# A decoder block on eight cores: the norms taken by tokens, squares summed on VectorE alone, and four transfers moved

## The chip, the cores and the metric

One Trainium2 chip, all eight of its cores, one launch. Each core has TensorE (matrix products into PSUM), VectorE (DVE), ScalarE (ACT), GpSimd (POOL) and SyncE (SP, here only a DMA queue), and 16 DMA engines between its memory (SBUF) and the chip's (HBM). The metric is the device time in microseconds of the slowest core.

## The reference

The reference is one hybrid decoder block over 528 tokens (16 meta tokens and 512 of the input) with 1024 features. What the change touches is the first half of it: the norm before the first feed-forward part, and the norm before the mixers.

```python
def rmsnorm(x, g):
    x32 = x.astype(jnp.float32)
    y = x32 * lax.rsqrt(jnp.mean(x32 * x32, axis=-1, keepdims=True) + EPS)
    return (y * g.astype(jnp.float32)).astype(x.dtype)

h = h + 0.5 * swiglu(rmsnorm(h, norm_ffn1), w_gate, w_up, w_down)
u = rmsnorm(h, norm_mix)
z = u @ w_in
# a gated linear attention branch and a sparse attention branch from z (top 128 keys of an
# index score, softmax with a relative bias), gates, merge, w_out, a second SwiGLU, a last norm
```

## The kernel before, in words

Each core computes the first feed-forward part for all 528 tokens and, from the mixers on, only its own 64 tokens. Features lie in partitions and tokens in columns: `hT` holds x as 8 slices of 128 x 528. The fp32 products of the first part are made of three cheaper ones: every operand is split into a rounded high half and the remainder. `xh` (ScalarE, `gained`, L473) and `xl` (VectorE, `x_low`, L1189) are the halves of x with the gain applied; `wh` (ScalarE, `hi`, L470) and `wl` (POOL, `lo`, L412) are the halves of the weights. A *chunk* is one block of 128 output features: TensorE (`chunk_mm`, L740) runs over 8 slices of 128 features, three products each, two halves of 264 tokens each. The weights come in a stream of 97 chunks: gate and up by turns, after each part of 3 or 4 of those the down chunks that use them, then 5 chunks of the mixers' shared input. `raw` has three buffers for arriving weights (SP queue, L364), and so have `wh` and `wl`; a new load waits for `w_lo` of three chunks before. TensorE's outputs go to three pairs of PSUM banks in turn, so chunk 3 needs the pair of chunk 0, evacuated.

The factor 1/rms of a token is applied when a chunk leaves PSUM (`normed`, L1211), not to x. So TensorE can start before the norm is known. The norm of a token is a sum over partitions: the 8 slices are squared, added on VectorE into `ssum` (`add_square`, L1198 and L1201), and TensorE multiplies the result with a 128 x 128 matrix of 1/1024 (`norm_sum`, L748), which gives every partition the mean square of all tokens. ScalarE takes the root over 128 x 528 (L483) and VectorE the reciprocal over 128 x 528 (`inv_rms`, L1205) into `rstd`.

In the prelude (the first 35 us or so) the squares of the first four slices are made by POOL (L421), and those of the last four by ScalarE (`square`, L479). TensorE first runs products of `mean` with itself that nothing uses (L778), then chunks 0 and 1 by turns of four slices, then `norm_sum(0)`, then chunk 2. The second norm comes after the last down chunk: the 8 slices of the new `hT` are gained, split, squared (ScalarE) and added as they leave PSUM, TensorE runs the chunk "misc", `norm_sum(1)` and two further chunks.

The queues: SP issues the first weight chunk, x in four pieces of two slices with the second chunk after the first piece, then the third chunk, some constants, and the stream. After the stream it loads the core's own weights in pieces of up to 2 MB into a ring of five slots (L374), each when TensorE has used what lay there. ScalarE's queue loads `vecs` (the gains) and `ident` at the start, and ScalarE waits for both before its first `xh`. It also issues the four `strip` transfers (L534): 128 x 528 values each, read from a line of biases in HBM with an access pattern of 2 heads, 64 tokens backwards and 528 columns. They stand between the last `square` and the root of the second norm; VectorE uses them at L1357, 100 us later. ScalarE's later steps named here are the four Relus of the index scores (L566), `zb` (L542), and from L568 on the transposed queries, with a transfer of `gnorm` between (L572).

Of the kernel before, what the change touches and what calls it, by code (L numbers as in the profile page):

```python
# [29 lines left out]
P = 128  # L30
D = 1024
KT = D // P
# [27 lines left out]
WARMUP = 14  # L60
CONSTS = 4
GATE_BANKS = (4, 5, 7)
UTOK_ORDER = (1, 2, 3, 4, 0)
# [70 lines left out]
def build(nc, io):  # L134
    ctx = ExitStack()
    with ctx:
# [38 lines left out]
        nmax = put("nmax", [P, TILES])  # L175
        rowsum = put("rowsum", [P, TILES])
# [24 lines left out]
        ssum = put("ssum", [P, NT])  # L201
        sq = [put(f"sq{i}", [P, NT]) for i in range(2)]
# [101 lines left out]
        def sq_of(n, m):  # L304

            return sq[m % 2] if n or m < 2 or m >= 6 else (zg, sg, g2, actf)[m - 2]

# [10 lines left out]
        names = """consts consts2 biases w_hi w_lo w_used evac x_hi x_lo squared squared_p ss_acc ss_sum rms_ok  # L318
# [33 lines left out]
        def _(sp):  # L352
# [55 lines left out]
        def _(pool):  # L408
# [52 lines left out]
        def _(act):  # L461
            act.dma_start(vecs[:, :], io["vecs"]).then_inc(s["consts"], 16)
            act.dma_start(ident[:, :], io["ident"]).then_inc(s["consts"], 16)
# [12 lines left out]
            def square(n, m):  # L476
                if n or m >= 6:
                    act.wait_ge(s["ss_acc"], n * KT + m - 1 if n else m - 5)
                act.activation(sq_of(n, m)[:, :], hT[:, m, :], ACT.Square).then_inc(s["squared"], 1)  # L479
# [4 lines left out]

            hi(0)
            act.wait_ge(s["consts"], 32)
            for m in range(KT):
# [1087 lines left out]
```

## Time and profile before

| | |
|---|---|
| times of three runs | 717.8, 717.81, 719.41 us; median 717.81 |
| profiled execution | 718.96 us; span of the slowest core (4) 717.1 us |
| spans of the eight cores | 707.6 to 717.1 us |
| granted TensorE clock, mean | 0.979 to 0.985 of full speed |
| busy over the span | TensorE 681.2 us (95%), VectorE 281.4 (39%), ScalarE 206.6 (29%), POOL 201.1 (28%) |
| transfers | 123.42 MB, 172 GB/s in the mean |

A share of the whole span hides the stages: until about 424 us TensorE works through the weight stream, then come the mixers and the second feed-forward part, with a core's own weights loaded in large pieces. All times below are from the profiled execution, on its slowest core, counted from the first instruction.

### The profile page before, as it was taken

What the parts mean: (1) busy time and instruction counts of PE and PEld (TensorE: products, weight loads), DVE (VectorE), ACT (ScalarE), POOL (GpSimd) and SP (SyncE); (2) the same over time, 40 slices, a digit from 0 to 9 for tenths busy, and PEclk for the clock granted to TensorE, in tenths of its full rate; (3) what the DMA queues carried; (4) which work ended last, traced back from release to release, by engine and by line L of the source; (5) the groups of instructions that cost most, each with busy time, mean ns of one, the idle gap of its engine ahead of it and who ended that gap; (6) DMA issues with size and microseconds to landing.
All of it is one profiled execution on the core that took longest, in us unless ns stands there. A gap on an engine that the chain in (4) does not pass through costs nothing. (4 is left out here: it accounts for less than half of the span.)

```text
span 717.1 us, 11231 instructions; the slowest of 8 cores (707.6 to 717.1 us)
## 1 busy us (share of the span) xinstructions
PE 681.2 (95%) x4955; PEld 570.3 (80%) x4955; DVE 281.4 (39%) x345; ACT 206.6 (29%) x314; POOL 201.1 (28%) x140
## 2 busy tenths in 40 slices
PE   5699999999999999999999989989999999999875
PEld 4699999899999999999999988835666844753343
DVE  3863263265326423543354776294523000011101
ACT  4332322222222222222222634217635320111010
POOL 2532633543364245424542442010080000000000
PEclk8989999999999999999999999999999999999989
DMA  8233833842552233213421322456981798699992
GB/s 237 72 108 88 278 106 82 277 142 74 165 188 74 59 99 128 72 57 104 143 64 45 108 106 110 164 225 202 320 317 57 299 327 314 216 322 330 328 353 123
DMA packets 24503, 123.42 MB, mean 172 GB/s; under 512 B 2864, under 2 KB 5680, under 8 KB 19976
## 3 DMA queue, kind: packets, MB, share of 16 engines
q1 hardware_dynamic: 23344, 121.14, 51.4%
q10 hardware_dynamic: 1112, 1.57, 0.7%
q8 instruction: 39, 0.64, 0.4%
q14 instruction: 8, 0.07, 0.0%
HBM read 122.42 MB, written 0.28 MB: 171 GB/s over the span
## 5 line engine op out<-in xcount | busy, mean ns | idle before, releaser
L412 POOL TENSOR_TENSOR wl<-raw,wh 128x1024 fp32r<-128x1024 f32 (+2 forms) x96 | 175.3, 1829 | 263.5 <-ACT wh L470 263.5
L740 PE MATMUL pb<-xh,wh 128*128 128x264 f32 x784 | 163.3, 290 | 12.7 <-DVE xl L1189 10.9
L740 PE MATMUL pb<-xl,wh 128*128 128x264 f32 x784 | 161.6, 288 | 0.0
L740 PE MATMUL pb<-xh,wl 128*128 128x264 f32 x784 | 161.3, 287 | 0.0
L470 ACT ACTIVATE wh<-raw 128x1024 fp32r<-128x1024 f32 (+2 forms) x97 | 80.6, 831 | 263.5 <-PE pb L740 241.6
L740 PEld LDWEIGHTS pb<-xh,wh 128*128 128x128 f32 x784 | 124.0, 191 | 16.0 <-issue 7.9
L740 PEld LDWEIGHTS pb<-xl,wh 128*128 128x128 f32 x784 | 123.3, 191 | 0.0
L740 PEld LDWEIGHTS pb<-xh,wl 128*128 128x128 f32 x784 | 123.2, 191 | 0.0
L740 PE MATMUL pb<-ah,wh 128*128 128x264 f32 x352 | 71.8, 285 | 0.0
L740 PE MATMUL pb<-ah,wl 128*128 128x264 f32 x352 | 71.6, 285 | 0.0
L740 PE MATMUL pb<-al,wh 128*128 128x264 f32 x352 | 71.6, 285 | 0.0
L1250 DVE SCALAR_TENSOR_TENSOR hT<-pb,hT 128x528 f32<-128x528 f32 x48 | 33.6, 707 | 71.8 <-PE pb L740 71.8
L740 PEld LDWEIGHTS pb<-ah,wh 128*128 128x128 f32 x352 | 54.8, 188 | 0.2
L740 PEld LDWEIGHTS pb<-al,wh 128*128 128x128 f32 x352 | 54.6, 188 | 0.0
L740 PEld LDWEIGHTS pb<-ah,wl 128*128 128x128 f32 x352 | 54.5, 188 | 0.0
L1229 DVE TENSOR_TENSOR g<-zg,sg 128x528 f32<-128x528 f32 x22 | 42.9, 1951 | 18.9 <-ACT sg L520 18.9
L999 PE MATMUL pb<-pT,utok 128*128 128x256 f32 (+1 forms) x128 | 43.6, 485 | 0.0
L1238 DVE TENSOR_TENSOR al<-actf,ah 128x528 fp32r<-128x528 f32 x22 | 35.7, 1623 | 19.3 <-ACT ah L524 19.3
L1211 DVE TENSOR_TENSOR zg<-pb,rstd 128x528 f32<-128x528 f32 x22 | 15.6, 708 | 63.2 <-PE pb L740 63.1
L999 PEld LDWEIGHTS pb<-pT,utok 128*128 128x128 f32 x128 | 23.7, 190 | 14.5 <-issue 12.7
L762 PE MATMUL pb<-ring,u 128*64 128x512 f32 (+1 forms) x176 | 32.5, 519 | 1.9 <-DMA ring<-in_w_own 1.9
L979 PE MATMUL pb<-u,qkT 128*128 128x264 f32 x128 | 29.6, 388 | 0.0
(251 smaller groups left out, 613.1 us busy)
## 6 DMA issues: line engine op xcount, KB each, us to landing
ring<-in_w_own SPq DMA_DIRECT2D x20, 2048.0 KB, 12.5
raw<-in_w_up SPq DMA_DIRECT2D x44, 512.0 KB, 3.8
ring<-in_w_own SPq DMA_DIRECT2D x20, 512.0 KB, 5.4
raw<-in_w_down SPq DMA_DIRECT2D x32, 256.0 KB, 2.7
late_gla<-in_w_own SPq DMA_DIRECT2D x3, 2048.0 KB, 16.3
late_bias<-in_w_own SPq DMA_DIRECT2D x3, 2048.0 KB, 19.3
late_rows<-in_w_own SPq DMA_DIRECT2D x3, 2048.0 KB, 21.0
ring<-in_w_own SPq DMA_DIRECT2D x3, 1536.0 KB, 24.5
```

The lines of the kernel that those rows point to most:

```text
L412: pool.tensor_tensor(wl[:, g % SPLIT, 0:cols], raw[:, g % RAW, 0:cols], f(wh[:, g % SPLIT, 0:cols]), ALU.subtract).then_inc(s["w_lo"], 1)
L470: act.activation(wh[:, g % SPLIT, 0:cols], raw[:, g % RAW, 0:cols], ACT.Copy).then_inc(s["w_hi"], 1)
L740: mm = pe.matmul(pb[:, b + i, 0:HALF], w, x[:, k, i * HALF:(i + 1) * HALF], start=k == 0 and n == 0, stop=k == kts - 1 and n == 2)
L762: mm = pe.matmul(pb[g * OWN:(g + 1) * OWN, bank, 0:n], x(k0 + k), ring_at(name)[:, c:c + n], start=k0 + k == 0, stop=k0 + k == KT - 1)
L979: mm = pe.matmul(pb[:, 2 * (t % 2) + i, 0:HALF], qkT[:, k, t * P:(t + 1) * P], u[:, k, i * HALF:(i + 1) * HALF], start=k == 0, stop=k == K ...
L999: mm = pe.matmul(pb[:, bank, 0:n_out], utok[0:n, c - 1, m * P:(m + 1) * P], pT[0:n, c - 1, cols], start=False, stop=c == len(CHUNKS) - 1)
L1211: dve.tensor_tensor(two(dst), wide(PAIR[g]), two(rstd[:, :]), ALU.mult).then_inc(s["evac"], 1)
L1229: dve.tensor_tensor(g2[:, :], zg[:, :], sg[:, :], ALU.mult).then_inc(s["gated"], 1)
L1238: dve.tensor_tensor(al[:, k, :], actf[:, :], f(ah[:, k, :]), ALU.subtract).then_inc(s["act_lo"], 1)
L1250: dve.scalar_tensor_tensor(out=two(hT[:, m, :]), in0=wide(PAIR[g]), scalar=0.5, in1=two(hT[:, m, :]), op0=ALU.mult, op1=ALU.add).then_inc( ...
```

## The change

- Squares are made by ScalarE alone, for both norms. `sq` has eight tiles (three of its own, and zg, sg, g2, actf, rstd), so no square waits for an addition. VectorE adds in place into `sq[0]`: seven additions instead of a copy and seven additions.
- POOL makes no square, and no weight remainder before chunk 3; VectorE makes the remainders of chunks 0, 1 and 2, between its `x_low` and its additions.
- `norm_sum` multiplies the summed squares (as weights, 88 tokens at a time) with one column of 1/1024: six matmuls, whose output is 88 partitions x 6, one number per token. Root and reciprocal are taken over 88 x 6. Then `spread` makes six matmuls with one column of these broadcast as weights and 88 columns of the identity, which puts every token's value in all partitions, and ScalarE copies it from PSUM to `rstd`.
- TensorE's order: chunks 0 and 1, slices 0 and 1 of chunk 2, `norm_sum(0)`, slices 2 to 4, `spread(0)`, slices 5 to 7. In the second norm `spread(1)` stands behind three slices of the chunk after `norm_sum(1)`.
- `vecs` is waited for alone; `ident` is loaded by SP among the constants. The second weight chunk is issued after the second piece of x. ScalarE loads the table of Sigmoid ahead of the copy to `rstd`. The products ahead of the first chunk are 22 instead of 14.
- The four `strip` transfers are issued by ScalarE behind the Relus of the index scores.

```diff
-WARMUP = 14
-CONSTS = 4
+WARMUP = 22
+CONSTS = 5
+SPAN, SPANS = 88, NT // 88
@@ tiles
-        nmax = put("nmax", [P, TILES])
-        rowsum = put("rowsum", [P, TILES])
+        few = [put(f"few{i}", [P, 8]) for i in range(2)]
+        rms_few, rstd_few = (x[0:SPAN, 0:SPANS] for x in few)
+        nmax, rowsum = (x[:, 0:TILES] for x in few)
-        ssum = put("ssum", [P, NT])
-        sq = [put(f"sq{i}", [P, NT]) for i in range(2)]
+        sq = [put(f"sq{i}", [P, NT]) for i in range(3)] + [zg, sg, g2, actf, rstd]
@@ SP
-                if n == 0:
+                if n == 1:
                     stream(1)
-            for t, name in ((admit, "admit"), (stack, "stack"), (masks, "lvlmask"), (wlr, "w_lr")):
+            for t, name in ((ident, "ident"), (admit, "admit"), (stack, "stack"), (masks, "lvlmask"), (wlr, "w_lr")):
@@ POOL
-            pool.wait_ge(s["w_lo"], 1)
-            lo(1)
-            for m in range(KT // 2):
-                if m % 2 == 0:
-                    pool.wait_ge(h_in[m // 2], 16)
-                pool.tensor_tensor(sq_of(0, m)[:, :], hT[:, m, :], hT[:, m, :], ALU.mult).then_inc(s["squared_p"], 1)
-            for g in range(2, G_END):
+            pool.wait_ge(s["w_lo"], SPLIT)
+            for g in range(SPLIT, G_END):
                 lo(g)
@@ ScalarE
-            act.dma_start(ident[:, :], io["ident"]).then_inc(s["consts"], 16)
+            def square(m):
+                act.activation(sq[m][:, :], hT[:, m, :], ACT.Square).then_inc(s["squared"], 1)
+            def mean_root(n):
+                act.activation(rms2[:, :], eps[:, :], ACT.Sqrt)
+                act.wait_ge(s["ss_sum"], n + 1)
+                act.activation(rms_few, pb[0:SPAN, 4, 0:SPANS], ACT.Sqrt, bias=eps[0:SPAN, :]).then_inc(s["rms_ok"], 1)
+            def spread_rstd(n):
+                act.wait_ge(s["spread"], n + 1)
+                act.activation(two(rstd[:, :]), wide(4), ACT.Copy).then_inc(s["rstd_ok"], 1)
             for m in range(KT):
                 if m % 2 == 0:
                     act.wait_ge(h_in[m // 2], 16)
                 gained(m, V_FFN1)
-                if m == 1:
+                if m == 3:
                     hi(1)
-            for m in range(KT // 2, KT):
-                square(0, m)
-                if m == KT // 2:
-                    hi(2)
+                elif m in (5, 7):
+                    square(m // 2 - 2)
+            square(2)
+            hi(2)
+            for m in range(3, KT):
+                square(m)
             hi(SPLIT)
             act.wait_ge(s["eps_ok"], 1)
-            act.activation(rms2[:, :], eps[:, :], ACT.Sqrt)
-            act.wait_ge(s["ss_sum"], 1)
-            root(two(sq[0][:, :]), wide(4), s["rms_ok"])
+            mean_root(0)
+            act.activation(frms[:, :], eps[:, :], ACT.Sigmoid)
+            spread_rstd(0)
...
             act.wait_ge(s["act_lo"], FT)
-            act.wait_ge(s["line_st"], 16)
-            for t in range(TILES):
-                act.dma_start(strip[:, t, :], bass.AP(bias_line, t * (AH // TILES) * LINE + OWN - 1,
-                                                      [[LINE, AH // TILES], [-1, OWN], [1, NT]])).then_inc(s["strip_in"], 16)
-            act.activation(rms2[:, :], eps[:, :], ACT.Sqrt)
-            act.wait_ge(s["ss_sum"], 2)
-            root(two(sq[0][:, :]), wide(4), s["rms_ok"])
+            mean_root(1)
+            spread_rstd(1)
...
                 act.activation(two(t1[n % 2][:, :]), wide(4 + 2 * (n % 2)), ACT.Relu).then_inc(s["s_relu"], 1)
+            for t in range(TILES):
+                act.dma_start(strip[:, t, :], bass.AP(bias_line, t * (AH // TILES) * LINE + OWN - 1,
+                                                      [[LINE, AH // TILES], [-1, OWN], [1, NT]])).then_inc(s["strip_in"], 16)
@@ TensorE
             def norm_sum(n):
-                pe.wait_ge(s["ss_acc"], KT * (n + 1))
-                for i in range(2):
-                    mm = pe.matmul(pb[:, 4 + i, 0:HALF], mean[:, :], ssum[:, i * HALF:(i + 1) * HALF], start=True, stop=True)
+                pe.wait_ge(s["ss_acc"], (KT - 1) * (n + 1))
+                for i in range(SPANS):
+                    mm = pe.matmul(pb[0:SPAN, 4, i:i + 1], sq[0][:, i * SPAN:(i + 1) * SPAN], mean[:, 0:1], start=True, stop=True)
                 mm.then_inc(s["ss_sum"], 1)
+            def spread(n):
+                if n == 0:
+                    pe.wait_ge(s["consts2"], 16 * CONSTS)
+                pe.wait_ge(s["few_ok"], n + 1)
+                for i in range(SPANS):
+                    o = i % 3 * SPAN
+                    mm = pe.matmul(pb[:, 4 + i // 3, o:o + SPAN], rstd_few[:, i:i + 1].to_broadcast([SPAN, P]),
+                                   ident[0:SPAN, 0:SPAN], start=True, stop=True)
+                mm.then_inc(s["spread"], 1)
@@ VectorE
+            lo(0)
+            dve.wait_ge(s["vecs_in"], 16)
             for m in range(KT):
                 x_low(m, V_FFN1, 0)
-            for m in range(KT):
+                if m == 3:
+                    lo(1)
+            for m in range(1, KT):
+                if m == 4:
+                    lo(2)
                 add_square(0, m)
-                dve.reciprocal(rstd[:, :], sq[0][:, :]).then_inc(s["rstd_ok"], 1)
+                dve.reciprocal(rstd_few, rms_few).then_inc(s["few_ok"], 1)
```

## Rows read from the trace of the kernel before

**Rows 1.** A stretch by engine: busy us (instructions), granted clock, DMA share, GB/s.
```profile
62.00:384.00 322.00, 320.21 (x2614) 319.73 (x2615) 138.10 (x132) 85.67 (x116) 136.94 (x77) 1.00 0.40 121
```

**Rows 2.** TensorE in order of time: start, length, line, what, idle before.
```profile
33.69 2.13 PE L748 MATMUL pb<-ssum,mean 128*128 128x264 f32 x4 [4.32 <-DVE ssum L1201]
```

**Rows 3.** A stretch behind that gap (clock is the third number from the end).
```profile
36.00:38.00 2.00, 2.00 (x11) 2.00 (x10) 1.41 (x1) 1.84 (x2) 0.00 (x0) 0.50 0.00 0
```

**Rows 4.** VectorE's timeline in the prelude and the first chunks.
```profile
7.77 1.23 DVE L1215 TENSOR_TENSOR wl<-raw,wh 128x1024 fp32r<-128x1024 f32 x1 [6.91 <-ACT wh L470]
11.77 1.45 DVE L1189 SCALAR_TENSOR_TENSOR xl<-hT,vecs,xh 128x528 fp32r<-128x528 f32 x2 [2.77 <-ACT xh L473]
14.53 10.86 DVE L1189 SCALAR_TENSOR_TENSOR xl<-hT,vecs,xh 128x528 fp32r<-128x528 f32 x6 [1.31 <-ACT xh L473]
...
27.47 0.71 DVE L1201 TENSOR_TENSOR ssum<-ssum,sg 128x528 f32<-128x528 f32 x1
28.28 2.91 DVE L1201 TENSOR_TENSOR ssum<-ssum,g 128x528 f32<-128x528 f32 x1
...
36.59 3.45 DVE L1205 RECIPROCAL rstd<-sq 128x528 f32<-128x528 f32 x1 [2.96 <-ACT sq L483]
...
55.18 0.71 DVE L1211 TENSOR_TENSOR zg<-pb,rstd 128x528 f32<-128x528 f32 x1 [3.22 <-PE pb L740]
...
61.02 0.71 DVE L1236 TENSOR_TENSOR actf<-pb,g 128x528 f32<-128x528 f32 x1 [2.92 <-PE pb L740]
```

**Rows 5.** ScalarE's timeline there: the second and the fourth piece of x.
```profile
13.77 1.36 ACT L473 ACTIVATE xh<-hT,vecs 128x528 fp32r<-128x528 f32 x2 [0.22 <-DMA hT<-in_xT]
...
17.52 1.36 ACT L473 ACTIVATE xh<-hT,vecs 128x528 fp32r<-128x528 f32 x2 [0.28 <-DMA hT<-in_xT]
```

**Rows 6.** POOL's timeline there: its first weight remainder.
```profile
13.69 2.37 POOL L412 TENSOR_TENSOR wl<-raw,wh 128x1024 fp32r<-128x1024 f32 x1 [12.76 <-ACT wh L470]
```

**Rows 7.** Chain of waits (start, length, what): two fp32 matmuls over 264 columns.
```profile
463.06 0.89 PE pb L875 x4
```

**Rows 8.** Timeline late in the kernel: sixteen one-column fp32 matmuls, then root, reciprocal.
```profile
645.53 1.05 PE L1150 MATMUL pb<-mean,h2s 128*64 128x1 f32 x32
...
646.62 0.26 ACT L483 ACTIVATE rms<-pb,eps 128x1 f32<-128x1 f32 x1 [6.82 <-PE pb L1150]
...
646.92 0.16 DVE L1429 RECIPROCAL rstd<-rms 128x1 f32<-128x1 f32 x1 [6.65 <-ACT rms L483]
```

**Rows 9.** ScalarE's queue before the second norm's root.
```profile
420.19 10.12 ACTq L534 DMA_DIRECT2D strip<-bias_line  x3
```

**Rows 10.** TensorE behind the second norm.
```profile
443.87 0.51 PE L817 MATMUL pb<-mz,wz 48*128 48x264 f32 x2 [0.28 <-ACT zb L542]
```

**Rows 11.** Stretches from the second norm to the tail, columns as in rows 1.
```profile
422.00:424.00 2.00, 0.00 (x0) 0.00 (x1) 2.00 (x2) 0.00 (x0) 1.38 (x1) 1.00 0.12 46
...
425.30:428.50 3.20, 3.20 (x14) 3.00 (x13) 0.00 (x0) 0.00 (x0) 0.00 (x0) 0.50 0.13 48
...
463.00:473.30 10.30, 10.30 (x63) 6.32 (x63) 9.00 (x18) 0.00 (x0) 2.25 (x5) 1.00 0.01 2
473.30:486.20 12.90, 11.04 (x54) 3.48 (x50) 12.31 (x26) 2.75 (x8) 0.00 (x0) 1.00 0.88 336
...
538.00:551.00 13.00, 13.00 (x65) 8.38 (x61) 3.59 (x13) 4.84 (x10) 0.00 (x0) 1.00 0.00 0
...
609.00:613.30 4.30, 4.30 (x13) 1.79 (x13) 0.00 (x0) 0.60 (x1) 0.00 (x0) 1.00 0.00 2
613.30:668.00 54.70, 54.57 (x450) 29.68 (x452) 6.47 (x14) 7.68 (x15) 0.00 (x0) 1.00 0.96 312
```

**Rows 12.** ScalarE's first work behind the last Relu.
```profile
475.04 0.38 ACT L568 ACTIVATE qo<-pb 128x256 f32<-128x256 f32 x1 [13.73 <-PE pb L754]
```

**Rows 13.** Chain of waits: the load of the second half of gr.
```profile
471.24 9.74 DMA ring<-in_w_own
```

**Rows 14.** TensorE when that load has landed.
```profile
481.02 3.65 PE L762 MATMUL pb<-ring,u 128*64 128x512 f32 x16 [1.86 <-DMA ring<-in_w_own]
```

More of the change, by code:

```diff
@@ L302, in halves @@
             return x.rearrange("p (g j) t -> p g j t", g=2)
-        def sq_of(n, m):
-            return sq[m % 2] if n or m < 2 or m >= 6 else (zg, sg, g2, actf)[m - 2]
         late = {}
@@ L316, in ring_at @@
             return late[s_][:, :] if s_ in late else ring[:, s_, :]
-        names = """consts consts2 biases w_hi w_lo w_used evac x_hi x_lo squared squared_p ss_acc ss_sum rms_ok
+        names = """vecs_in consts2 biases w_hi w_lo w_used evac x_hi x_lo squared ss_acc ss_sum rms_ok few_ok spread
             rstd_ok eps_ok lvl_cast ones_ok anew zh_ok wz_ok mz_ok ukeep_ok um_ok prm_ok ul_ok prm_in pl_ok gnorm_in
@@ L461, in _ @@
         def _(act):
-            act.dma_start(vecs[:, :], io["vecs"]).then_inc(s["consts"], 16)
-            act.dma_start(ident[:, :], io["ident"]).then_inc(s["consts"], 16)
+            act.dma_start(vecs[:, :], io["vecs"]).then_inc(s["vecs_in"], 16)
             def hi(g):
@@ L474, in gained @@
                    .then_inc(s["x_hi"], 1)
[L476 to L479, printed above, removed]
+            def square(m):
+                act.activation(sq[m][:, :], hT[:, m, :], ACT.Square).then_inc(s["squared"], 1)
             def root(out, mean_square, then):
                 act.activation(out, mean_square, ACT.Sqrt, bias=eps[:, :]).then_inc(then, 1)
+            def mean_root(n):
[5 more added lines that the diff above has]
+                act.activation(two(rstd[:, :]), wide(4), ACT.Copy).then_inc(s["rstd_ok"], 1)
             hi(0)
-            act.wait_ge(s["consts"], 32)
+            act.wait_ge(s["vecs_in"], 16)
             for m in range(KT):
@@ L528, in _ @@
                     gained(m, V_MIX)
[L529 removed]
+                    square(m)
             act.wait_ge(s["act_lo"], FT)
[L532 to L538 removed]
+            mean_root(1)
+            spread_rstd(1)
             def gate_logits(h):
@@ L794, in _ @@
                         chunk_mm(1, KT, xh, xl, None, ks)
+                elif g == 2:
+                    chunk_mm(2, KT, xh, xl, None, range(0, 2))
                     norm_sum(0)
+                    chunk_mm(2, KT, xh, xl, None, range(2, 5))
+                    spread(0)
+                    chunk_mm(2, KT, xh, xl, None, range(5, KT))
                 elif g > 1:
@@ L822, in _ @@
             norm_sum(1)
-            chunk_mm(G_MISC + 1, KT, xh, xl)
+            chunk_mm(G_MISC + 1, KT, xh, xl, None, range(0, 3))
+            spread(1)
+            chunk_mm(G_MISC + 1, KT, xh, xl, None, range(3, KT))
             chunk_mm(G_MISC + 2, KT, xh, xl)
@@ L1192, in add_square @@
             def add_square(n, m):
-                if n == 0 and m < KT // 2:
-                    dve.wait_ge(s["squared_p"], m + 1)
-                else:
-                    dve.wait_ge(s["squared"], KT // 2 * n + m + 1 if n else m - KT // 2 + 1)
-                if m == 0:
-                    dve.tensor_copy(ssum[:, :], sq_of(n, 0)[:, :]).then_inc(s["ss_acc"], 1)
-                else:
-                    dve.wait_ge(s["ss_acc"], KT * n + m)
-                    dve.tensor_tensor(ssum[:, :], ssum[:, :], sq_of(n, m)[:, :], ALU.add).then_inc(s["ss_acc"], 1)
+                dve.wait_ge(s["squared"], KT * n + m + 1)
+                if m > 1:
+                    dve.wait_ge(s["ss_acc"], (KT - 1) * n + m - 1)
+                dve.tensor_tensor(sq[0][:, :], sq[0][:, :], sq[m][:, :], ALU.add).then_inc(s["ss_acc"], 1)
             def inv_rms(n):
                 dve.wait_ge(s["rms_ok"], n + 1)
-                dve.reciprocal(rstd[:, :], sq[0][:, :]).then_inc(s["rstd_ok"], 1)
+                dve.reciprocal(rstd_few, rms_few).then_inc(s["few_ok"], 1)
                 dve.wait_ge(s["rstd_ok"], n + 1)
@@ L1253, in _ @@
                         x_low(m - 1, V_MIX, 1)
-                        add_square(1, m - 1)
+                        if m > 1:
+                            add_square(1, m - 1)
             x_low(KT - 1, V_MIX, 1)
```

7 lines of the change are left out of this document (3 added, 4 removed).

## The prediction, made before the changed kernel was built or run

> **What bounds the kernel now.** I read the views in this order: busy time by stretch, TensorE's timeline at its rare gaps, the timelines of the engines that fill the prelude, then the same around the second norm, and last the transfers by stretch up to the end. The reader is to see in each:
>
> - From 62 to 384 us TensorE is busy 320.21 of 322 us at full clock [rows 1]. Whatever moves the start of that stretch moves its end by as much: the other engines and the transfers are released by TensorE's progress.
> - In the prelude TensorE has one big hole: 4.32 us before the norm's four matmuls, ended by VectorE's last addition of squares, so at 33.69 us [rows 2]. After it the granted clock is 0.50, the 1.2 GHz level [rows 3], though before it TensorE had run at 2.4.
> - VectorE makes the first two low halves of x in 1.45 us (0.73 each), the next six take 10.86 (1.81 each) [rows 4], in just the time in which POOL makes its weight remainder and squares [rows 6].
> - From 538 to 551 and from 609 to 613.3 us nothing is transferred at all, and from 613.3 on the DMA engines are 96% busy [rows 11]. The tail is bound by transfers, but its first one waits for TensorE. So a shift of TensorE before 538 us reaches the end.
>
> **The change part by part, prelude (slowest core).**
>
> *Start.* vecs alone is waited for, ident comes later, and the second half-megabyte of x ahead of the second weight chunk. First x_low stays near 11.6 us (11.77 now [rows 4]): the first piece of x lands with ident, so I give this 0.1 to 0.2 us. The second weight chunk trades places with a piece of x: where that piece was taken up at 13.77 us [rows 5] the chunk now is. ScalarE's rounding of 1,024 columns is 1.1 to 1.3 us, estimated from its 0.68 for 528 in the same row, so VectorE starts the remainder at about 15.0 and, by its own 1.23 us for the same shape [rows 4], ends at 16.2; POOL ended it at 16.06 (13.69 plus 2.37) [rows 6]. No gain, no loss.
>
> *VectorE without POOL beside it.* The last piece of x is taken up at 17.52 [rows 5] either way. At 0.73 a piece x_low ends near 20.1 us, where it now ends at 25.39 (14.53 plus 10.86). Then seven additions at a pitch of 0.81 (27.47 to 28.28) [rows 4] and one remainder of 1.23: 5.67 plus 1.3. ScalarE has two squares, a rounding and another square (3 x 0.68 plus 1.1) to do after its last xh at 19.2, so the third addition can't start before some 22.3; that adds about 0.5. Sum complete at 27.6 us instead of 33.6. The copy that began the sum (0.42) is gone. Cover: if POOL's first remainder (about 25.6 to 28) meets the last additions, one of them stretches as the 2.91 at 28.28 does [rows 4]: 0 to 2 us, of which I take 0.2.
>
> *TensorE.* One chunk takes 5.84 us (55.18 to 61.02, two evacuations that TensorE releases [rows 4]), 0.73 per slice. From 16.2 us twelve slices are left of chunks 0 and 1: 25.0 us, or 26.4 if the first slices run at 1.2 GHz, where they ended at 29.4 (33.69 less 4.32 [rows 2]). Two slices of chunk 2 take it to 26.5 to 27.9, so the hole before the norm shrinks from 4.32 to between 0 and 1.1 us.
>
> *The norm itself.* Six fp32 matmuls with one column and six with 88 replace four passes over 264 columns, which took 2.13 us here at 1.2 GHz, with the next chunk's start inside it [rows 2], and 0.89 for another sum of this shape at 2.4 GHz [rows 7]. One-column passes with 64 weight columns take 1.05/32 = 0.033 us each [rows 8]; twelve with 88 columns are 0.4 at this pitch and 2.7 at the 0.22 of a long pass; I take 0.5, nearest to the many small ones. The twelve passes over 88 columns are a third of 0.22 each by columns (0.9) or all of it (2.7, the lesser cost of a short pass being unknown); I take 1.1, nearer the first, as the one-column passes show that a pass may be much shorter than 0.22. Added wait: spread, in front of the last three slices of chunk 2, waits for root and reciprocal, 0.26 and 0.16 us on few numbers [rows 8], behind three slices (2.2 us) of work: hidden, with over a microsecond to spare. The table load before the root lies under additions on VectorE; the 3.45 us reciprocal [rows 4] becomes 0.16 and its place is taken by the spread and ScalarE's copy of 0.7. Then chunk 3 needs the first evacuation: spread ends at 31.7, rstd 32.8, evacuation 33.6, chunk 2 ends 33.8. That is the tightest place, and I allow 0.4 there.
>
> Chunk 2 thus ends near 34.2 us. Before it ended at 61.02 less 3 x 5.84 = 43.5. **Prelude: -9.3 us**, bounds -5 to -10. It divides into 4 from undisturbed VectorE before the hole, 3.5 of the hole, 2 from the clock, the norm even.
>
> **Second norm.** ScalarE is held 10.12 us issuing three of the four strips, and only then does table, root and reciprocal [rows 9]. It looks like the largest prize, but TensorE has two whole chunks in that time; the only stall that I find behind it is 0.28 us for zb [rows 10]. Gain 0.3. The 2.09 us hole before the norm (no TensorE at 422 to 424) stays, since VectorE works on the same low halves beside the same POOL remainders, and so does the 3.2 us at 0.50 behind it [rows 11]. TensorE's norm costs 1.6 for 0.89: +0.7. **Sum +0.4**, bounds -1 (the new passes hidden or shorter) to +4 (both kinds at 2.7).
>
> **The strips, moved.** They are now issued behind the last Relu. ScalarE is idle there for 13.73 us, from 461.3 to 475.04 [rows 12], so issues of about 10.8 us are covered. The transfer is another thing. Strips alone keep the DMA share at 0.13 of 16, that is two engines, at 48 GB/s [rows 11]: 4 x 264 KB (128 x 528 x 4 bytes each) last some 22 us. Before, these began at 420 and had no other transfer beside them. Now they run from about 463 to 485. Until 473.3 the engines are empty, then come two loads of 2 MB at 0.88 busy [rows 11], the first of them (the second half of gr) issued at 471.24, landing 9.74 us later [rows 13], and TensorE already waits 1.86 us for it [rows 14]. At 473.3 there are 12 us of strips left on two engines. A load has 128 KB on each, 32 pieces of 4 KB; one strip row of 2112 B is 0.088 us at the 24 GB/s of one engine. In turn, row for row, the load is delayed by 32 x 0.088 = 2.8 us; by nothing if strips yield, by 12 if they go first. I take 2.8, since the ends are both extreme orders, and 0.2 for a clock that may fall in the longer hole. **+3.0**, ends 0 and +12.
>
> The Trainium skill, "DMA: Bandwidth & Descriptors", section "Queues, rings and completion order", says that each DMA engine takes its queues in turn packet by packet, a packet being some 9 to 17 descriptors and at most 64, which is one whole strip's share of an engine. By the nearer figure the two queues would share as row for row, about 2.8 us; by the largest, two strip packets of 64 rows (11.3 us) would pass ahead of the load, and the sum would be -8.9 + 11.3 = +2.4, near the last rival below.
>
> **Sum:** -9.3 + 0.4 + 3.0 = -5.9 us. The profiled execution was 718.96 us (span 717.1 and 1.9 around it), 1.15 over the median of the shown runs. So 713.1 on its scale, 711.9 on the median's.
>
> **Rivals.**
>
> *Strips free of cost.* For it: 10 us with no transfers before the load [rows 11]. Against: the strips need 21.6 and the load is already late. -8.9: 708.9 us.
>
> *Half of the prelude.* Chunk 3 waits for the first evacuation, or a POOL remainder meets the additions and each costs 2 us, and the clock falls in a hole of 1 us or more. For it: 3.2 us at 0.50 came after only 2.09 us idle [rows 11]. Against: no hole over 1.1 us is left by my times. -3: 714.8 us.
>
> *The tail hides it.* The loads from 613.3 on set the end and start no earlier. Against: no transfer in the 4.3 us ahead [rows 11], so they wait for TensorE. 717.8 us.
>
> *Slower: the strips go first.* On the two engines the load lands only when all strips are in, or all but one. TensorE then waits up to 12 us more, at a place on the chain that set the end [rows 13], and loses part of 3 us at 1.2 GHz behind it. -8.9 + 12 + 1.2 = +4.3: 722.1 us. It decides from a delay of 9 us on. For it: ScalarE's fourth issue took over 5 us, so the queue holds many strip rows at once. Against: the load has 14 untouched engines and its pieces on the other two are queued when only half of the strips is left.
>
> **How the numbers follow.** Forecast (-4.5 to -7.5) 0.45; strips free 0.27; half prelude 0.14; tail 0.06; slower 0.08. About 0.3% (2 us) can be told from no change. Faster 0.87 (the first three, less a little), same 0.05, slower 0.08. The range takes the free strips and the prelude's best (-10.2) and half of the prelude with its lower end (-1.8): 707.6 to 716.0; outside lie tail and slower, some 0.15.
>
> **What would show it.** x_low at 0.8 us each and its last end near 20; norm matmuls near 27.7 with a hole under 1.1 us; clock 1.00 at 30 to 38 us; chunk 3's evacuation some 9 us earlier; rstd of the second norm near 431 less the shift, with TensorE unmoved by it; TensorE's wait for the second half of gr at 4 to 5 us instead of 1.86. I am wrong if this wait is under 2.5 or over 8 us, if chunk 2 ends after 37 us, or if the chunks that follow do not keep the shift.

## The result: 7.7 us slower, where 5.9 us less were forecast

The changed kernel took 725.49 us (median of 4 runs, 723.4 to 726.52) beside 717.81 us for the kernel before: ratio 1.010, 95% interval 1.007 to 1.013. The forecast was 711.9 us, range 707.6 to 716.0. The profiled execution of the changed kernel took 724.73 us with a span of 722.9; core 4 is the slowest in both profiles, and all rows below are of this core unless another is named. All times and ratios here and below are of executions at the usual granted clock; those in which the cores of a die show a lower one and take longer are left out.

### The profile after: the gain lasts until 468 us

First the stretches of the changed kernel, columns as in rows 1:

```profile
27.00:29.03 2.03, 1.10 (x13) 1.10 (x14) 0.77 (x2) 0.00 (x0) 0.00 (x0) 1.00 0.00 0
29.03:32.70 3.67, 3.67 (x20) 3.67 (x19) 0.19 (x1) 1.75 (x3) 0.00 (x0) 0.54 0.00 0
32.70:36.00 3.30, 3.30 (x31) 3.30 (x30) 0.71 (x1) 1.02 (x2) 0.00 (x0) 1.00 0.06 13
62.00:384.00 322.00, 322.00 (x2634) 321.94 (x2634) 138.63 (x132) 84.51 (x113) 135.67 (x75) 1.00 0.40 122
414.80:421.90 7.10, 7.09 (x37) 7.09 (x37) 1.36 (x3) 0.26 (x1) 0.00 (x0) 0.52 0.00 0
468.00:490.00 22.00, 8.89 (x32) 3.13 (x34) 16.40 (x33) 2.15 (x7) 0.00 (x0) 0.69 0.58 199
```

The long stretch is fuller than before, 322.00 busy for 320.21 [rows 1], so what the prelude gains arrives at its end, and 1.8 us more. The stretch from 414.80 lies behind the second norm's hole: 7.1 us at 0.52, where before it was 3.2 us at 0.50 [rows 11]. The last line is new: 22 us with TensorE at work in 8.89 of them, where before it was busy in all but 2 of them [rows 11].

VectorE in the prelude, its timeline:

```profile
10.97 2.81 DVE L1207 SCALAR_TENSOR_TENSOR xl<-hT,vecs,xh 128x528 fp32r<-128x528 f32 x4 [2.44 <-ACT xh L464]
...
17.73 1.45 DVE L1207 SCALAR_TENSOR_TENSOR xl<-hT,vecs,xh 128x528 fp32r<-128x528 f32 x2 [0.34 <-ACT xh L464]
...
24.29 2.78 DVE L1214 TENSOR_TENSOR sq<-sq,actf 128x528 f32<-128x528 f32 x1
27.17 0.71 DVE L1214 TENSOR_TENSOR sq<-sq,rstd 128x528 f32<-128x528 f32 x1
...
34.85 0.71 DVE L1224 TENSOR_TENSOR zg<-pb,rstd 128x528 f32<-128x528 f32 x1 [5.30 <-ACT rstd L483]
...
54.12 0.71 DVE L1257 TENSOR_TENSOR actf<-pb,g 128x528 f32<-128x528 f32 x1 [2.95 <-PE pb L740]
```

Each low half of x takes 0.70 us where six of them took 1.81 [rows 4]; the last is done at 19.2 instead of 25.4, the sum at 27.88 instead of 33.7. The addition at 24.29 took 2.78, not 0.7. The evacuation that stood at 61.02 [rows 4] is at 54.12: the chunks come 6.90 us earlier.

GpSimd made a weight remainder beside that addition, its timeline shows:

```profile
24.11 2.39 POOL L409 TENSOR_TENSOR wl<-raw,wh 128x1024 fp32r<-128x1024 f32 x1 [23.17 <-ACT wh L461]
```

The remainder runs to 26.50, the addition ends 0.57 us after that. The Trainium skill, "SBUF — State Buffer", section "SBUF: two separate sides", calls the port pair that the two engines share an exclusive lock for a whole instruction. These two rows agree: the addition ends 0.57 us behind the end of the remainder.

TensorE's timeline, at the norms and behind the last Relu:

```profile
27.93 1.10 PE L748 MATMUL pb<-mean,sq 128*88 128x1 f32 x12 [1.09 <-DVE sq L1214]
...
32.70 1.47 PE L758 MATMUL pb<-ident,few 88*128 88x88 f32 x12
...
414.81 0.79 PE L740 MATMUL pb<-xh,wh 128*128 128x264 f32 x2 [2.09 <-DVE xl L1207]
...
416.27 1.82 PE L748 MATMUL pb<-mean,sq 128*88 128x1 f32 x12
...
421.90 1.47 PE L758 MATMUL pb<-ident,few 88*128 88x88 f32 x12
...
432.83 0.44 PE L846 MATMUL pb<-ident,misc 128*64 128x128 f32 x4
...
468.27 3.65 PE L773 MATMUL pb<-ring,u 128*64 128x512 f32 x16
485.04 1.11 PE L765 MATMUL pb<-ident,dqtok 128*128 128x128 f32 x4 [13.11 <-ACT dqtok L573]
486.08 5.56 PE L773 MATMUL pb<-ring,u 128*64 128x512 f32 x16
```

Three rows of TensorE's timeline in the kernel before belong beside these. The first is its longest wait in the weight stream, which the changed kernel does not have; the others are the product behind the second norm's hole and the one that follows the two chunks:

```profile
134.80 0.48 PE L740 MATMUL pb<-xh,wh 128*128 128x264 f32 x2 [1.50 <-POOL wl L412]
...
424.00 0.52 PE L740 MATMUL pb<-xh,wh 128*128 128x264 f32 x2 [2.09 <-DVE xl L1189]
...
439.11 0.44 PE L828 MATMUL pb<-ident,misc 128*64 128x128 f32 x4
```

So on this core the changed kernel is 6.90 us ahead in the first chunks, 9.19 when it comes out of the second norm's hole (414.81 for 424.00), and only 6.28 two chunks later (432.83 for 439.11). The cores differ: over all eight the lead is 3.2 to 10.7 us in the first chunks, 7.3 in the mean, then 7.6 at the last down chunk and 6.9 at the copy qo.

ScalarE's timeline over the same time (ACTq is its sequencer, issuing transfers):

```profile
454.06 10.60 ACTq L565 DMA_DIRECT2D strip<-bias_line  x4
468.38 0.38 ACT L568 ACTIVATE qo<-pb 128x256 f32<-128x256 f32 x1 [13.72 <-PE pb L765]
468.44 15.90 ACTq L572 DMA_DIRECT2D gnorm<-in_gnorm  x1
484.39 0.60 ACT L573 ACTIVATE dqtok<-pb 128x512 f32<-128x512 f32 x1 [15.62 <-issue]
```

and of the chain of waits there the piece that TensorE stands behind:

```profile
471.95 12.39 ACTq L572
```

The copy qo stands at 468.38 for 475.04 [rows 12]: 6.66 us gained. The strips' four issues are indeed covered. But the next transfer on the same engine, gnorm (128 KB, wanted much later), is held for 15.90 us (13.0 to 15.9 on the eight cores); before, nothing held it. The copy dqtok stands behind it and TensorE behind the copy. The product that began at 481.02 before [rows 14] begins at 486.08. From +6.65 gained, the kernel is 7.0 behind: **13.6 us lost in one place**. By rows: the new wait 13.11, less the old wait of 1.86 for the load, plus 0.45 for the transposes and 1.91 for the product (5.56 for 3.65), both partly at the lower clock (granted 0.69 in the stretch).

The transfers hide a second loss behind it. From the view of the transfers, first the issues at 464 to 466 us (count, size, us from issue to landing), then the two hardware queues at 462 to 466, 466 to 470 and 470 to 474 us (packets, MB, share of 16 engines); q1 is SyncE's, with the loads, q10 is ScalarE's, with the strips:

```profile
ring<-in_w_own SPq DMA_DIRECT2D x1, 2048.0 KB, 14.8
...
q10 hardware_dynamic: 96, 0.20, 13.0%
...
q1 hardware_dynamic: 64, 1.05, 77.4%
q10 hardware_dynamic: 61, 0.12, 9.8%
...
q1 hardware_dynamic: 89, 1.26, 97.7%
q10 hardware_dynamic: 8, 0.02, 2.6%
```

The second half of gr, issued at 464.58 us, took 14.8 us to land for 9.74 [rows 13]. The strips moved 24 rows per us alone, 15 per us at 466 to 470 us, where the load's data begins, and 2 per us behind that. So they did not go first; after a few microseconds they nearly stood still. By the trace's semaphore events 14 of the load's 16 shares had landed by 474.6 us, the fifteenth landed at 475.3 and the last at 479.4. Only one or two shares were late, which fits the two engines that carry the strips.

With that landing the 13.6 us part in three. Without the hold the product could have begun at some 479.45 us in place of 486.08: 6.6 us are the held queue. The load landed 5.1 us later behind its issue than before, and the product behind it took 1.9 us longer.

### The profile page after: what moved, and what is told of

The parts are those of the page before. It is cut to its first block, busy times and chain, and to the rows that moved or that the text cites. A ratio compares the mean times of both kernels' runs of the same rounds, so it can differ in the third digit from the quotient of the medians.

```text
span 722.9 us, 11342 instructions; the slowest of 8 cores (712.1 to 722.9 us)
## 1 busy us (share of the span) xinstructions
PE 686.1 (95%) x5011; PEld 576.1 (80%) x5011; DVE 272.5 (38%) x345; ACT 208.9 (29%) x321; POOL 190.2 (26%) x134
## 4 chain that ended last, share of the span: by engine, by line
PE 84%; DMA 7%; DVE 4%; ACT 2%; ACTq 2%; issue 1%; SPq 0%; DVEq 0%
PE pb L740 54%; PE pb L773 9%; PE pb L1017 5%; DMA ring<-in_w_own 5%; PE pb L997 4%; PE pb L1102 2%; DVE sq L1214 2%; ACTq L572 2%; DMA hT<-in_xT 2%; DVE xl L1207 1%; PE pb L918 1%; PE pb L1037 1%; PE pb L1079 1%; PE pb L1144 1%; PE pb L765 1%; PE pb L1187 1%
## 5 line engine op out<-in xcount | busy, mean ns | idle before, releaser
L409 POOL TENSOR_TENSOR wl<-raw,wh 128x1024 fp32r<-128x1024 f32 (+2 forms) x94 | 170.2, 1815 | 267.8 <-ACT wh L461 267.8
L773 PE MATMUL pb<-ring,u 128*64 128x512 f32 (+1 forms) x176 | 34.4, 542 | 0.0
```

Source lines behind the costliest of these rows:

```text
L409: pool.tensor_tensor(wl[:, g % SPLIT, 0:cols], raw[:, g % RAW, 0:cols], f(wh[:, g % SPLIT, 0:cols]), ALU.subtract).then_inc(s["w_lo"], 1)
L773: mm = pe.matmul(pb[g * OWN:(g + 1) * OWN, bank, 0:n], x(k0 + k), ring_at(name)[:, c:c + n], start=k0 + k == 0, stop=k0 + k == KT - 1)
```

## The experiments

Two theories for the 13.6 us. **H (held queue):** gnorm's issue behind the strips' on one queue is the loss. **L (late load):** the strips delay the load of gr, and the wait at gnorm only covers the same time. Later the question was whether the place or the form of the strips' transfers matters, and what the 2.4 us are that the prelude fell short of the forecast. Ratios are to the kernel before, run on the same chip.

### 1. gnorm issued by SyncE, ahead of the late loads

```diff
 (SP)  +  if name == "ga0":
       +      sp.wait_ge(s["w_used"], G_END)
       +      sp.dma_start(gnorm[:, :], io["gnorm"])...
 (ACT) -  act.dma_start(gnorm[:, :], io["gnorm"])...
```

> The changed kernel with one edit: the gnorm transfer is issued by SP, ahead of the load of ga0, and no longer by ScalarE between qo and the copy of dq. Theory Q (ScalarE's queue takes no fifth transfer while strips lie in it, so the copy of dq waited 15.9 us behind the issue): that wait is gone, TensorE goes on until it needs the second half of gr, which still lands late, at 14.8 instead of 9.7 us from issue. About 5.6 us of the 13.1 us stall go, and 0 to 2 us of low clock behind it: 718 to 720 us. Theory C (the late load alone is the cost): no change, 725 us. A gain of 13 us (712) would say that the load was late through gnorm too.

Measured 721.24 us, ratio 1.0017 (1.0005 to 1.003). The wait for dqtok is gone on all cores. TensorE on the slowest core (6):

```profile
478.11 5.35 PE L775 MATMUL pb<-ring,u 128*64 128x512 f32 x16 [4.13 <-DMA ring<-in_w_own]
```

Most of the 7.7 us comes back, and a wait for the load appears, 2.8 to 5.0 us on the eight cores, where core 4 of the kernel before had 1.86. On the scale of the first comparison the ratio gives 719.0 us, inside the expected 718 to 720. On two cores, not the slowest, TensorE also waited 3.4 and 4.8 us at the scores, for VectorE's work on the strips.

### 2. gnorm issued on ScalarE, but behind the copies of dqtok, dqT and ko

```diff
-            act.dma_start(gnorm[:, :], io["gnorm"])...      (ahead of dqtok)
...
                 act.activation(ko[...], kT[h][...], ACT.Copy)...
+            act.dma_start(gnorm[:, :], io["gnorm"])...
```

> The changed kernel with gnorm's issue behind the four copies of ko on ScalarE instead of ahead of the copy of the direct query's first bank; nothing else is moved, strips and loads go out in the same order. If the held queue is a loss of its own (6.7 us of the 13.6 us between the gla query and the first wk product), the hold of 13 to 16 us comes later, or is gone, without TensorE waiting at the direct query's transposes; the late load stays: 5 us less than the changed kernel, ratio 1.003 (1.000 to 1.005), and TensorE waits up to 5 us for the load. If the strips' transfers set the end whatever the queue does, VectorE's additions of the strips come late, TensorE waits behind them at the scores, and the ratio stays above 1.007.

Measured ratio 1.0001 (0.9979 to 1.0023), with no transfer in another queue. ScalarE, then TensorE, on its slowest core (3):

```profile
467.29 0.59 ACT L572 ACTIVATE dqtok<-pb 128x512 f32<-128x512 f32 x1
...
471.19 10.30 ACTq L579 DMA_DIRECT2D gnorm<-in_gnorm  x1
...
476.44 6.16 PE L773 MATMUL pb<-ring,u 128*64 128x512 f32 x16 [5.30 <-DMA ring<-in_w_own]
```

gnorm is still held (7.7 to 10.3 us), but nothing stands behind it. This is H: the ratio falls from 1.010 to 1.000, so the hold costs 7 us of the changed kernel's time (6 by experiment 1, and 6.6 by the rows above). What stays is L: the wait of 5.30 for 1.86 and the product at 6.16 for 3.65, together 5.95 us, which just eat the 6.65 gained.

### 3. The kernel before, with only the strips moved

```diff
-            (four strip transfers, ahead of the second root)
+            (the same four, behind the last Relu)
```

> The kernel before with one edit: its strips issued behind the Relus of the index scores. If the loss belongs to this move alone, this kernel shows all of it without any of the norm's change: 717.8 + 13.6 = 731.4 us (730 to 733), with ScalarE held for some 16 us at gnorm. If the loss needs the new norm (an earlier second norm, other tiles), it is 718 to 723.

Measured 728.57 us, ratio 1.0114 (1.008 to 1.0147). So the move alone, without any of the norms' changes, is slower, but by 8.2 us and not by the expected 13.6. Nor was gnorm held for 16 us on any core: for 4.4 to 6.7 us on three, and not at all on the other five. Core 1, gnorm's issue and what TensorE waits for:

```profile
467.28 5.87 ACTq L571 DMA_DIRECT2D gnorm<-in_gnorm  x1
473.85 0.66 PE L753 MATMUL pb<-ident,dqtok 128*128 128x128 f32 x4 [3.09 <-ACT dqtok L572]
```

Core 2, the slowest:

```profile
473.90 0.36 ACTq L571 DMA_DIRECT2D gnorm<-in_gnorm  x1
485.99 6.29 PE L761 MATMUL pb<-ring,u 128*64 128x512 f32 x16 [8.03 <-DMA ring<-in_w_own]
```

Here gnorm is not held at all and the load is 8.03 us late instead. On two cores (1 and 5) VectorE's work on the strips came late in turn, and TensorE waited 7.96 us at the scores. One conflict thus shows in three forms: a held queue, a late load, late strips. When the queue holds gnorm 16 us and when not at all is open: in both kernels gnorm is asked for some 4 us after the fourth strip was issued.

### 4. The changed kernel with the strips in their old place

```diff
             act.wait_ge(s["act_lo"], FT)
+            act.wait_ge(s["ss_acc"], 2 * (KT - 1))
+            (the four strip transfers)
             mean_root(1)
```

> The changed kernel with the four strips issued where they stood, ahead of the second norm's root, behind a wait for the last addition (their tiles hold squares now). No strip is in flight when the loads come, so the loss at 468 to 486 us (13.6 us) is gone under Q and C alike. But the root now stands on TensorE's path: 10.7 us of issues from 415.4 us put root and reciprocal at about 428.2, and TensorE wants the spread at 421.9: a stall of 6.4 us and up to 1 of clock. 725.5 - 13.6 + 7 = 719 us. A rival says that ScalarE's hold before the root costs nothing, as in the kernel before: 712.

Measured ratio 1.0077 (1.0057 to 1.0096): a miss. ScalarE's issues and TensorE's spread on the slowest core (6):

```profile
418.42 11.26 ACTq L536 DMA_DIRECT2D strip<-bias_line  x4
...
431.63 2.86 PE L759 MATMUL pb<-ident,few 88*128 88x88 f32 x12 [7.36 <-DVE few L1219]
```

and a stretch behind that wait:

```profile
434.00:437.00 3.00, 3.00 (x16) 3.00 (x16) 1.83 (x3) 2.04 (x3) 0.84 (x1) 0.50 0.13 52
```

The loss at 468 us is gone, but the root now stands behind 11.3 us of issues. The wait was 7.36 us for the 6.4 expected, and the clock behind it stood at 0.50 until some 439 us, about 4 us lost where up to 1 was expected. Before, two whole chunks lay between norm and first use; the changed kernel's spread stands after three slices. So the new norm needs these four transfers elsewhere.

### 5. One transfer per head

The four transfers have two heads as their slowest dimension; here eight transfers have 16 rows of shifted copies as theirs, the same bytes.

```diff
-bias_line = nc.dram_tensor("bias_line", (AH, LINE), F32)
+bias_line = nc.dram_tensor("bias_line", (AH, 16, LINE), F32)
-for t in range(TILES): ... [[LINE, AH // TILES], [-1, OWN], [1, NT]]
+for h in range(AH):    ... [[LINE - 4, 16], [-1, 4], [1, NT]]
```

> The changed kernel with the strips as eight transfers, one for each head, read from 16 shifted copies of the line so that the outer step is positive and has 16 values; same place, same bytes into SBUF (16 times 19 KB are stored early instead of 19 KB). If two engines carrying all the strips are the cause, 1.08 MB over all 16 takes some 4 us and is done before the first load: no hold at gnorm, the load in 9.7 us, 725.5 - 13.6 = 712 us (711 to 713.5). If it is the moved place that costs, whatever the engines, it stays over 720.

Measured 715.07 us, ratio 0.9928 (0.9906 to 0.9949). The ratio gives 712.6 us on the scale of the first comparison, inside the expected 711 to 713.5. The issues (eight, 132 KB each, landing after 2.8 us) are over before the load begins, and gnorm's issue takes 0.35 us on every core:

```profile
strip<-bias_line ACTq DMA_DIRECT2D x8, 132.0 KB, 2.8
```

The Trainium skill, "DMA: Bandwidth & Descriptors", section "Why a DMA increments its semaphore by 16 and not by 1", says that a transfer is spread over the largest number of engines, at most 16, that divides the slowest dimension on both of its sides: two for the old form. The share of 0.13 of 16 [rows 11] agrees. The new form also changes the size and the number of the transfers and shortens their issues to 5.1 us; no run parts these from the number of engines. On the slowest core (5) TensorE still waited 2.87 us for the load.

### 6. The same form in the kernel before, old place and new place

```diff
+(as 5, on the kernel before; once with the eight transfers ahead of the second root,
+ once behind the last Relu)
```

> The kernel before with its strips by heads over 16 engines, in their old place ahead of the root. ScalarE's hold falls from 10.7 to about 5 us. If that hold was covered by two chunks on TensorE, as predicted, nothing changes but the 0.3 us for zb: ratio 0.999 to 1.000. If it was on the path after all, up to 5 us are gained, 0.993.

> The kernel before, with one transfer per head for the strips, placed behind the Relus as in the change. Beside it stands the same kernel with these transfers in their old place (0.9972) and the kernel before with the four old transfers behind the Relus (1.0114). Theory F (the loss lies in the form of the strips' transfers, two of 16 DMA engines each, and the place alone is harmless): 0.997, between 0.995 and 0.9995. Theory G (the place costs something even so, since 8 strips share the DMA engines with the load of 2 MB on which the direct query waits): the load lands 2 us or so later after its issue than in the old place, ratio 0.9995 to 1.003. The gain of the earlier start of the indexer's query was 5 us and only 3.2 us came out at the end with the strips in the new place, which speaks for G.

Old place: ratio 0.9972 (0.9956 to 0.9987). New place: 716.25 and 716.7 us beside 716.86 for the kernel before. Two runs give no interval, but they are within the expected band of "the place is harmless" and 8 us from experiment 3, which differs from it in the form of the transfers alone. Why the old place gained 2 us is open.

### 7. The prelude: norm later, and other parts of the change

```diff
-chunk_mm(2, ..., range(0, 2)); norm_sum(0); chunk_mm(2, ..., range(2, 5)); spread(0)
+chunk_mm(2, ..., range(0, 4)); norm_sum(0); chunk_mm(2, ..., range(4, 6)); spread(0)
```

on top of experiment 5.

> The changed kernel with the strips by heads (as in e4) and one more edit: in chunk 2 the norm's sum stands behind four slices instead of two, and the spread two slices after it. To be set against e4, 0.9928 of the kernel before. The hole of 1.1 us before the sum goes, at the price of some 0.4 us before chunk 3. Theory H (the hole made the clock fall, 0.51 to 0.54 over 3.6 us behind it, worth 1.8): 2.5 us under e4, ratio 0.989. Theory S (the six one-column matmuls themselves let it fall): the low stretch stays, 0.5 to 1 us under e4, ratio 0.992.

Measured 710.32 us, ratio 0.9895 (0.9865 to 0.9925). Of the core with the longest span (7), TensorE and a stretch behind the norm:

```profile
28.37 1.10 PE L749 MATMUL pb<-mean,sq 128*88 128x1 f32 x12 [1.18 <-DVE sq L1215]
```

```profile
29.00:31.00 2.00, 2.00 (x20) 2.00 (x20) 0.19 (x1) 1.48 (x2) 0.00 (x0) 1.00 0.00 0
```

The clock stays at 1.00. But it does so on this core behind a hole of 1.18 us, as long as the 1.09 that was followed by 0.54 in the changed kernel. Between 20 and 40 us the mean granted clock is 1.00 on all eight cores, and 0.91 on two of them in experiment 5. The ratio is as expected, but its interval overlaps that of experiment 5 (0.9906 to 0.9949) and holds the 0.992 of the other theory too. Over the cores, the hole averages 0.2 us instead of the 0.8 of experiment 5, and the second gate's evacuation comes 1.3 us earlier.

That holes of this length cause the drop is not shown. Core 3 of the changed kernel speaks against a simple rule, with a longer hole and no drop behind it:

```profile
27.90 1.10 PE L748 MATMUL pb<-mean,sq 128*88 128x1 f32 x12 [2.42 <-DVE sq L1214]
```

```profile
30.00:33.00 3.00, 3.00 (x28) 3.00 (x27) 0.00 (x0) 1.15 (x3) 0.00 (x0) 1.00 0.00 0
```

```diff
+for m in range(4): pool.tensor_tensor((ah, al)[m % 2][:, 2 + m // 2, :], hT[:, m, :], hT[:, m, :], ALU.mult)
```

on top of experiment 5, products that nobody reads, to bring back GpSimd's company in the prelude.

> As e4, and POOL again makes four squares of x in the prelude, into tiles that nothing reads. Nothing waits for them. If POOL beside VectorE was what stretched x_low from 0.7 to 1.8 us a piece, VectorE's work of the prelude is slow again for as long as POOL's 6 us last and the sum is complete some 4 to 5 us later, and so is the end: e4 plus 4 us, ratio 0.998. If VectorE's earlier end came from the order of loads and ScalarE's work, it stays at 0.993.

Measured ratio 0.9914 (0.9883 to 0.9946), a miss. VectorE and GpSimd of core 7:

```profile
11.49 5.24 DVE L1212 SCALAR_TENSOR_TENSOR xl<-hT,vecs,xh 128x528 fp32r<-128x528 f32 x4 [2.62 <-ACT xh L468]
```

```profile
10.62 1.06 POOL L416 TENSOR_TENSOR ah<-hT 128x528 fp32r<-128x528 f32 x1 [9.68 <-DMA hT<-in_xT]
11.64 1.54 POOL L416 TENSOR_TENSOR al<-hT 128x528 fp32r<-128x528 f32 x1
```

The four low halves do stretch, from 2.81 to 5.24 us, but they would then have waited for x: the sum comes 0.2 to 0.4 us later. The added products were over at 16.2 us; in the kernel before, GpSimd worked on to 24.8. So the stretching is shown, and its price at the later pieces only argued.

```diff
-WARMUP = 22
+WARMUP = 14
```

> As e4 with 14 instead of 22 products ahead of the first chunk. The clock of the first slices was about 0.5 with 14 (the kernel before, 12.6 to 15.2 us) and with 22 (the changed one, 11.9 to 15.2): no difference from e4, 0.993. If the eight added ones held the clock up for part of the start, it is 1 to 2 us slower, 0.995.

Measured ratio 0.9924 (0.9898 to 0.995), the same as experiment 5.

### 8. The strips in a free window of ScalarE, and no GpSimd beside the additions

```diff
 act.activation(zh[GLR, :], misc[GLR, :], ACT.Copy).then_inc(s["zh_ok"], 1)
+(the eight strip transfers)
...
+if g == SPLIT: pool.wait_ge(s["ss_acc"], KT - 1)        (second run only)
```

> The changed kernel with one transfer per head, the first norm's pieces later (as in the run at 0.9895), and the strips issued behind the scaling of the mixer's misc rows (zh), where ScalarE idles 7.83 us before its next operation and the eight issues take 5.11 us. Theory G (place behind the Relus costs 2 to 3 us): 0.986 (0.983 to 0.988). Theory F (the place is harmless): 0.9895 (0.987 to 0.992), no difference. Issues that take longer here and hold the second gate-logit copy would show as a wait of TensorE for ScalarE at about 432 us and a ratio above 0.992.

> As the kernel of the run before it in this group, and GpSimd's first remainder (3) waits for the last addition of VectorE, so that no GpSimd operation stands beside the additions and the last of them is not stretched from about 0.6 to 2.8 us. Expected: the sum is complete 1.5 to 2 us earlier (about 25 us instead of 26.9), but TensorE's norm pieces stand behind four slices of chunk 2 anyway, so the path gains nothing from it: ratio the same as the kernel without it within 0.002. Rival: remainder 3 comes late for chunk 3 (GpSimd asks for it 1.5 to 4 us later than now), TensorE waits for it and the ratio is 0.003 to 0.006 higher. Rival: the earlier sum brings rstd and the second gate earlier by its 2 us: 0.0025 lower.

Measured ratios 0.9902 (0.9865 to 0.9939) and 0.9892 (0.985 to 0.9935). Issues and load on the slowest core (5) of the first:

```profile
429.12 5.38 ACTq L546 DMA_DIRECT2D strip<-bias_line  x8
...
477.07 3.65 PE L774 MATMUL pb<-ring,u 128*64 128x512 f32 x16 [0.81 <-DMA ring<-in_w_own]
```

The window is free and the load early, yet the time is that of the norm-later run of section 7: with 16 engines per transfer, the place behind the Relus costs nothing that can be told. In the second run the addition that had stretched is short again (slowest core, 3), and the sum comes 1.4 us earlier over the cores, again with no difference in the time:

```profile
23.06 0.71 DVE L1217 TENSOR_TENSOR sq<-sq,actf 128x528 f32<-128x528 f32 x1
```

The versions with one transfer per head and the norm later (0.9895, 0.9902, 0.9892) are 7 to 8 us faster than the kernel before and 14 to 15 faster than the change as made.

## Why the prediction was wrong

*Start and VectorE: right.* First low half at 10.97 for 11.6, 0.70 each for 0.73, the last done at 19.2 for 20.1, sum at 27.88 for 27.6. The end of the sum came out by errors that cancel: the low halves were done 0.9 us sooner, the additions with their remainder took 0.8 less than 7.5, and the GpSimd remainder beside them cost 2.1 us, where the prediction took 0.2 of a bound of 2 and left even that out of its 27.6 (20.1 + 5.67 + 1.3 + 0.5).

*TensorE's hole: right on this core.* 1.09 us, the upper end of 0 to 1.1; the eight cores have 0 to 2.42.

*The norm: mis-sized.* The one-column passes took 1.10 for 0.5, the spread 1.47 for 1.1. The 0.033 us each, read from 32 passes with 64 weight columns, did not carry over to 88 and other sources. The prediction's own steps also end the spread at 31.4 us (27.6 + 0.5 + 2.2 + 1.1), not at its 31.7, and its division of the gain, 4 + 3.5 + 2, makes 9.5 and not 9.3.

*The clock: failed.* The forecast was 1.00 at 30 to 38 us, the trace has 0.54 at 29.03 to 32.70, that is 3.67 x 0.46 = 1.7 us. The half-prelude rival had the condition ("a hole of 1 us or more"), and the prediction held it off by "no hole over 1.1", on the same number. Chunk 2 ends at 54.12 - 3 x 5.84 = 36.6 for 34.2. The prelude gave **-6.9 for -9.3**: 1.7 of the clock and 1.0 of the passes, less 0.3 that the other steps gave back.

*The chunks keep the shift: they enlarged it.* It grew from 6.90 to 9.19 us along the stream. Of these 2.3 us, 1.79 are TensorE's waits in the kernel before, 0.29 at 80.09 and 1.50 at 134.80 us, both for a GpSimd remainder; they are the 322.00 for 320.21. The prediction had read that idle time and given it no term. Why it is gone is open, and over the eight cores the stream gave 0.3 us in the mean. That -9.19 comes so near the forecast -9.3 is luck.

*Second norm: mis-sized.* From the end of the hole to the product behind the two chunks the kernel before took 15.11 us (424.00 to 439.11), the changed one 18.02 (414.81 to 432.83): 2.9 us lost, of which 0.4 came back by the score sum (456.41 for 463.06 [rows 7]). So **+2.5 for +0.4**. The hole of 2.09 us stayed, as forecast, but the low clock behind it did not: 7.1 us at 0.52 for 3.2 at 0.50, that is 1.8 us more. The other 1.1 us are the passes, forecast at 0.7. This is the slowest core; over the eight, the lead fell by 0.65 us in the mean between the last down chunk and qo.

*The strips: the step that failed.* It was forecast at +3.0 and measured **+13.6**. Three terms, 6.6 + 5.1 + 1.9:

- Left out: gnorm's issue on the same queue, 6.6 us. I used the idle time of 13.73 us up to the copy qo [rows 12] as cover for the issues, and stopped reading there. The next entry of that queue is another transfer, and the copy that releases TensorE stands behind it. Experiment 2 measures the term at 7 us. The fact that would have warned me stood in the prediction: its slower rival notes that a fourth issue took over 5 us, so that the queue can hold its engine, and I used it only to price the load.
- Mis-sized: the delay of the load, 5.1 us (14.83 for 9.74) for 2.8. The forecast let a strip row pass with each 4 KB piece of the load, 32 on each of the two engines. From 466.6 us, when the load's first packet moved, to its landing some 66 rows moved, 33 on each, or 2.9 us at 0.088. So the count of rows was right and the delay was not: the other 2.2 us are not explained by rows that went ahead. Nor was the order the forecast's: the strips' queue moved 61 packets between 466 and 470 us, and 8 in each of the next two stretches of 4 us. The Trainium skill's rule of packets in turn, from "DMA: Bandwidth & Descriptors", section "Queues, rings and completion order", would at its ceiling of 64 descriptors have meant 11.3 us by the prediction's estimate. The delay of 5.1 us does not bear that out.
- Mis-sized: the clock behind the wait, 1.9 for 0.2. On the slowest cores the product took 3.65 after waits of 0.81 (experiment 8) and 1.86 [rows 14], and 5.35 to 6.29 after waits of 4.13, 5.30 and 8.03: 1.7 to 2.6 us more once the wait is long. In between both occur: 5.35 after 1.94 on core 7 of the kernel before, 3.65 after 2.92 on core 4 of experiment 2.

So the sum on core 4 is -6.9 - 2.3 + 2.5 + 13.6 = +6.9 at this place, 7.0 by the rows above; the spans of the two profiles differ by 5.8 us and the medians by 7.7. The slower rival had the sign and the place, but not the mechanism; by its own condition, a load delay of 9 us or more, it did not occur. With the held queue taken away (experiment 2) the remaining terms are -6.65 + 5.95, no difference. With eight transfers of the new form and the clock kept, the strips' loss is gone, and what is left of the forecast is its -8.9. Measured were -7.0 to -7.8 us (0.9902 to 0.9892), of which up to 2 may be the new form's own (experiment 6).

## What to carry to other kernels

When a transfer's issue is moved to another place in an engine's queue, read on in that queue past the first covered operation: any later issue can be held as long as earlier transfers drain, and everything behind it waits. Before placing a transfer, ask over how many DMA engines it is spread: the same bytes as eight 16-engine transfers were harmless in a place where four 2-engine ones cost 8 us. And where a wait grows on the path, price the clock behind it from rows with a wait of that length, on several cores.

## What the runs showed of the hardware

- An issue of 128 KB on ScalarE's queue held the engine for 13.0 to 15.9 us behind four 264 KB transfers on two DMA engines, beside loads of 2 MB; for 7.7 to 10.3 us in experiment 2, and in experiment 3 for 4.4 to 6.7 us on three cores and 0.36 us on five. The rule behind it is open.
- Two queues on the same DMA engines: strip rows of 2112 B went down from 24 per us alone to 2 per us beside the loads. The load of 2 MB landed after 14.8 us for 9.74, with 14 of its 16 shares in after 10.
- Holes of 1.09 and 1.18 us were followed by a granted clock of 0.54 for 3.7 us in one run (the 1.2 GHz level most of that time) and by 1.00 in another; a hole of 2.42 us was followed by 1.00.
- Twelve fp32 matmuls of one column with 88 weight columns took 1.10 us at the 2.4 GHz level and 1.82 at the 1.2 GHz level; twelve of 88 columns took 1.47 and 2.86.
